# Modulation weights in another order: the head of the load queue, the attention and the merges of a two-block transformer kernel

### What does this kernel compute?

```python
def adaln(cond, w_mod, b_mod):
    return jnp.split(jax.nn.silu(cond) @ w_mod + b_mod, 6, axis=-1)

for i in range(DEPTH):                       # DEPTH = 2, w_mod[i] is 1024 x 6144
    sh1, sc1, gt1, sh2, sc2, gt2 = adaln(c, w_mod[i], b_mod[i])
    csh1, csc1, cgt1, csh2, csc2, cgt2 = adaln(c_ctx[None, :], w_mod[i], b_mod[i])
    update_ctx = i < DEPTH - 1
    x, ctx = mixer_sublayer(x, ctx, (sh1, sc1, gt1), (csh1, csc1, cgt1), lp, rope, update_ctx)
    x = x + gt2 * peer_ffn(modulate(rmsnorm(x, g_norm2[i]), sh2, sc2), ...)
    if update_ctx:
        ctx = ctx + cgt2 * peer_ffn(modulate(rmsnorm(ctx, g_norm2[i]), csh2, csc2), ...)
```

```python
m = (g[:, :, 0] * (a_o @ lp['wb_attn']) + g[:, :, 1] * (fourier_mix(zf) @ lp['wb_fnet'])
     + g[:, :, 2] * (conformer_conv(zc, lp) @ lp['wb_conv']))
return m @ lp['w_out']
```

### What was edited?

At the head of the load queue, `cols` and the first `w_mod` item come first, then the row `crow` (the conditions for VectorE), `const` and `hrow`. ScalarE waits for `cols` alone before its first instruction; TensorE starts its modulation without waiting for `const`. The attention has no products. The context's unused products of layer 1 (16 items, two products each instead of four) are left out, and the 20 whole and 16 single items stand in turns in the lots of the first seven merges. All loads of `w_mod_rows` remain.

```diff
--- before.py
+++ after.py
@@ -10,6 +10,8 @@
 
 
 from contextlib import ExitStack
+
+import itertools
 
 import numpy as np
 
@@ -184,14 +186,17 @@
                 s.mod_pe.append((item("w_mod", 0, i, 4096, "third", i), ring.take(), i))
                 s.mod_pe[i][0].release = ("ring", s.mod_pe[i][1])
                 s.mod_a += mod_items([(0, 4 + 2 * i), (0, 5 + 2 * i)], (4, 5))
-            rest = [(0, i) for i in range(8, 24)] + [(1, i) for i in range(24)]
+            whole = [(0, i) for i in range(12, 24)] + [(1, i) for i in range(8)]
+            alone = [(1, i) for i in range(8, 24)]
+            for j in range(DC - 1):
+                a, b = whole[(20 * j + 6) // 7:(20 * j + 26) // 7], alone[16 * j // 7:16 * (j + 1) // 7]
+                rest.append([it for pair in itertools.zip_longest(a, b) for it in pair if it])
         s.norm1 = ring.take(DC)
         s.zc = item("w_zc", l, 0, 8 * 512, "third", 0)
         s.conv_in = ring.take(4)
         s.zc.release = ("ring", s.conv_in + 3)
         s.wa = [item("w_a", l, i, 4 * 672, "middle", i) for i in range(2)]
-        s.mod_early = mod_items(rest[0:4], (5,))
-        rest = rest[4:]
+        s.mod_early = mod_items([(0, i) for i in range(8, 12)] if l == 0 else [], (5,))
         s.kvq = wide.take(4)
         for it in s.wa:
             it.release = ("wide", s.kvq + 3)
@@ -208,13 +213,10 @@
         s.cv_t = ring.take(s.n)
         s.cv_b = ring.take(2)
 
-        s.mod_b = mod_items(rest[0:2], (4, 5))
-
         def merge_item(j):
             return item("w_m", l, j, 4096, "third", j % 2)
 
         s.merge = [merge_item(0), merge_item(1)]
-        s.mod_b += mod_items(rest[2:8], (4, 5))
 
         N = HEADS * s.n
         s.N = N
@@ -233,7 +235,7 @@
             g = ring.take(2 * BRANCH)
             s.merge[j].release = ("ring", g + 2 * BRANCH - 1)
             s.merge[j] = s.merge[j], g
-            s.mods.append(mod_items(rest[8 + 4 * j:12 + 4 * j], (4, 5)))
+            s.mods.append(mod_items(rest[j] if j < len(rest) else [], (4, 5)))
             if j + 2 < DC:
                 s.merge.append(merge_item(j + 2))
         s.grow1 = grow(s.sets)
@@ -490,6 +492,7 @@
         crow_ready = sem("crow_ready")
         mod_read = sem("mod_read")
         params_in = sem("params_in")
+        cols_in = sem("cols_in")
         x_in = sem("x_in")
         rows_in = sem("rows_in")
         x_out = sem("x_out")
@@ -636,11 +639,7 @@
 
         @block.sync
         def _(sp_e):
-            sp_e.dma_start(const[:], w["const"]).then_inc(params_in, 16)
-            sp_e.dma_start(cols[:], w["cols"]).then_inc(params_in, 16)
-            sp_e.dma_start(hrow[:], w["hrow"].partition_broadcast(P)).then_inc(params_in, 16)
-            crow = grow[:, :, :].rearrange("p s d -> p (s d)")
-            sp_e.dma_start(crow, w["crow"].partition_broadcast(P)).then_inc(crow_in, 16)
+            sp_e.dma_start(cols[:], w["cols"]).then_inc(cols_in, 16)
             def release(it):
                 kind, g = it.release
                 if kind == "ring":
@@ -669,6 +668,11 @@
                         src = w["x"] if t < 2 else w["ctx"]
                         sp_e.dma_start(x[:, t, :], src[(t % 2) * P:(t % 2 + 1) * P, :]).then_inc(x_in, 16)
                 sp_e.dma_start(W(it), w[it.kind][it.l, it.i]).then_inc(weights_in[it.cut, it.at], 16)
+                if it is pl.items[0]:
+                    crow = grow[:, :, :].rearrange("p s d -> p (s d)")
+                    sp_e.dma_start(crow, w["crow"].partition_broadcast(P)).then_inc(crow_in, 16)
+                    sp_e.dma_start(const[:], w["const"]).then_inc(params_in, 16)
+                    sp_e.dma_start(hrow[:], w["hrow"].partition_broadcast(P)).then_inc(params_in, 16)
             for t in range(2):
                 sp_e.wait_ge(x_new, XNEW["ln", 3] - 1 + t)
                 sp_e.dma_start(out[t * P:(t + 1) * P, :], x[:, t, :]).then_inc(x_out, 16)
@@ -730,12 +734,13 @@
                         mm(bank(g0 + h)[:, :], K("ones"), dgrow[:, s, 4 * h:4 * h + 4, :],
                            start=True, stop=True).then_inc(ring_full[(g0 + h) % RING], 1)
 
-            pe.wait_ge(params_in, 48)
             pe.wait_ge(cond_ready, 2)
             for s in L:
                 l, n, T = s.l, s.n, s.n * P
                 for it, g, _ in s.mod_pe:
                     modulation(it, g)
+                if l == 0:
+                    pe.wait_ge(params_in, 32)
                 norm_transposes(s.norm1, XN["norm1", l], 4)
 
                 for j in range(DC):
@@ -1161,7 +1166,7 @@
 
                 act.wait_ge(act_order, v)
 
-            act.wait_ge(params_in, 48)
+            act.wait_ge(cols_in, 16)
             for s_ in range(2):
                 A(cond[:, :, s_], C("c", s_ * DC, DC), ACT.Silu).then_inc(cond_ready, 1)
             act.wait_ge(crow_in, 16)
@@ -1207,6 +1212,7 @@
                         A(grow[:, s_, h * 512:(h + 1) * 512], bank(g0 + h)[:, :], ACT.Copy)\
                             .then_inc(ring_free[(g0 + h) % RING], 1)
 
+            act.wait_ge(params_in, 32)
             act.wait_ge(x_in, 64)
             for s in L:
                 l, n, T = s.l, s.n, s.n * P
@@ -1562,7 +1568,8 @@
             def bc(ap, axis, shape):
                 return ap.unsqueeze(axis).to_broadcast(shape)
 
-            dve.wait_ge(params_in, 48)
+            dve.wait_ge(cols_in, 16)
+            dve.wait_ge(params_in, 32)
 
             dve.wait_ge(sp_ready, 1)
             V.tensor_scalar(sp[:, 16:24], sp[:, 8:16], 1.0, None, ALU.add).then_inc(sp_ready, 1)
@@ -1619,13 +1626,37 @@
                         junk_written[st] = did(V.tensor_tensor(mods, mods, bc(bias, 2, [P, 2, 2]), ALU.add))
 
 
+            def merge_products(lot, b):
+
+                units = [(it, m, st) for it in lot for m in range(2)
+                         for st in range(1 if it.l == 1 and it.i >= DC else 2)]
+                for it, m, st in units[len(units) * b // BRANCH:len(units) * (b + 1) // BRANCH]:
+                    one = it.l == 1 and it.i >= DC
+                    k = m if one else st
+                    if m == 0 and st == 0:
+                        here(dve, it)
+                    need(junk_written[k])
+                    ins = V.tensor_tensor_reduce(junk[k], W(it)[:, m * D:(m + 1) * D], grow[:, st, :], 1.0, 0.0,
+                                                 ALU.mult, ALU.add, mod[:, it.l, 2 * it.i + m, st:st + 1])
+                    if m == 0 or (st == 0 and not one):
+                        junk_written[k] = did(ins)
+                        continue
+                    ins.then_inc(mod_read, 1)
+                    dve.wait_ge(mod_read, it.count)
+                    need(junk_written[0])
+                    sets = 1 if one else 2
+                    bias = C("b_mod", it.l * 6 * DC + 2 * it.i, 2)
+                    mods = mod[:, it.l, 2 * it.i:2 * it.i + 2, 0:sets]
+                    junk_written[k] = did(V.tensor_tensor(mods, mods, bc(bias, 2, [P, 2, sets]), ALU.add))
+
             def scales(l, which):
 
                 gname = ("g_norm1", "g_norm2")[which]
                 sc = 3 * which + 1
+                n = 1 if (l, which) == (1, 1) else 2
                 return did(V.scalar_tensor_tensor(
-                    amod[:, l, which, :, :], mod[:, l, sc * DC:(sc + 1) * DC, :], 1.0,
-                    bc(C(gname, l * DC, DC), 2, [P, DC, 2]), ALU.add, ALU.mult))
+                    amod[:, l, which, :, 0:n], mod[:, l, sc * DC:(sc + 1) * DC, 0:n], 1.0,
+                    bc(C(gname, l * DC, DC), 2, [P, DC, n]), ALU.add, ALU.mult))
 
             def norm_rows(a, b, l, which):
 
@@ -1838,7 +1869,6 @@
                         need(v)
                         V.tensor_scalar(prob[:, j % 3, 0:kk], prob[:, j % 3, 0:kk], rinv[:, j % 4:j % 4 + 1],
                                         None, ALU.mult).then_inc(p_ready, 1)
-                        mod_products(s.mod_b, j, j + 1)
 
                 vs = {}
                 for j in range(DC):
@@ -1861,7 +1891,7 @@
                                 dve.wait_ge(m_ready, DC * l + j + 1)
                             else:
                                 vs[0, j] = did(ins)
-                        mod_products(s.mods[j], (0, 5, 10)[b], (5, 10, 16)[b])
+                        merge_products(s.mods[j], b)
                 if l == 0:
                     need(junk_written[1])
                     v = scales(0, 1)
```

### Where does the old version spend its time?

How to read it: one execution, slowest core, us unless ns; L and a number is a source line. 1 busy time by engine, 2 the same in 40 slices (tenths; PEclk the granted TensorE clock), 3 DMA queues, 4 the chain that set the end, 5 groups by cost and what they waited for, 6 DMA issues and landing times. The chain is left out here.

```text
span 3707.2 us, 34544 instructions
## 1 busy us (share of the span) xinstructions
PE 3072.7 (83%) x9132; PEld 1639.6 (44%) x9132; DVE 2106.4 (57%) x4951; ACT 995.6 (27%) x2925; POOL 1063.8 (29%) x820
## 2 busy tenths in 40 slices
PE   7789999777777777777778997777777889987998
PEld 5454444232332322232245863223322657774676
DVE  5887824677667767677647126776665432214223
ACT  2240012333333333333323112433332300014100
POOL 0000001555555555555520004555555000000000
PEclk9899999999999999999998999999999999997999
DMA  6125524999999999999951339999999424441343
GB/s 254 68 91 204 216 83 176 421 422 422 421 421 422 422 421 422 422 420 421 422 233 46 114 121 387 421 422 422 421 422 422 180 104 153 152 156 42 136 153 114
DMA packets 133022, 1037.41 MB, mean 280 GB/s; under 512 B 14768, under 2 KB 14896, under 8 KB 16304
## 3 DMA queue, kind: packets, MB, share of 16 engines
q0 software_dynamic: 110592, 805.36, 52.3%
q1 hardware_dynamic: 22320, 230.70, 16.5%
HBM read 1034.95 MB, written 1.05 MB: 279 GB/s over the span
## 5 line engine op out<-in xcount | busy, mean ns | idle before, releaser
L984 PE MATMUL wide<-arena 128*128 128x512 f32 x2304 | 1076.1, 611 | 349.0 <-ACT arena L1360 348.9
L1530 POOL DMA_INDIRECT arena<-in_uv_tab,arena x576 | 782.9, 1359 | 644.5 <-PE wide L984 550.9
L2017 DVE CUSTOM_DVE_ANT_0 arena<-arena,xn 128x1024 f32<-128x1024 f32 x576 | 704.4, 1225 | 383.7 <-DMA arena<-in_uv_tab,arena 370.6
L984 PEld LDWEIGHTS wide<-arena 128*128 128x128 f32 x2304 | 418.6, 191 | 978.2 <-ACT arena L1360 555.6
L984 PE MATMUL wide<-hT_b,arena 128*128 128x512 f32 x768 | 359.5, 611 | 119.8 <-ACT arena L1360 119.8
L1351 ACT ACTIVATE arena<-arena 128x2 f32<-128x2 f32 x384 | 78.7, 205 | 1219.7 <-DVE arena L2017 1219.7
L1077 PE MATMUL ring<-hT_b,wbuf 128*128 128x256 f32 x1536 | 343.0, 382 | 2.4 <-ACT hT_b L1374 2.4
L1530 POOL DMA_INDIRECT hT_b<-in_uv_tab,arena x192 | 258.7, 1347 | 229.4 <-PE wide L984 181.4
L1077 PEld LDWEIGHTS ring<-hT_b,wbuf 128*128 128x128 f32 x1536 | 294.7, 192 | 61.8 <-issue 23.2
L2017 DVE CUSTOM_DVE_ANT_0 hT_b<-hT_b,xn 128x1024 f32<-128x1024 f32 x192 | 235.0, 1224 | 149.4 <-DMA hT_b<-in_uv_tab,arena 149.4
L1520 POOL COPY arena<-arena 128x16 uint32 (+1 forms) x48 | 22.0, 459 | 938.0 <-DVE arena L1978 937.7
(11 more groups left out here) (267 smaller groups left out, 3030.6 us busy)
## 6 DMA issues: line engine op xcount, KB each, us to landing
wbuf<-in_w_ffn SPq DMA_DIRECT2D x48, 1536.0 KB, 6.3
wbuf<-in_w_mod_rows SPq DMA_DIRECT2D x44, 1024.0 KB, 5.0
wbuf<-in_w_m SPq DMA_DIRECT2D x16, 2048.0 KB, 8.4
arena<-in_uv_tab,arena POOLq DMA_INDIRECT x576, 12.5
wbuf<-in_w_out SPq DMA_DIRECT2D x4, 2048.0 KB, 7.5
wbuf<-in_w_query SPq DMA_DIRECT2D x4, 2048.0 KB, 7.5
wbuf<-in_lru_in SPq DMA_DIRECT2D x4, 2048.0 KB, 11.5
wbuf<-in_w_a SPq DMA_DIRECT2D x4, 1344.0 KB, 12.0
```

Of the source, the lines that this page charges most:

```text
L984: last = mm(wbank(g)[:, h * 512:(h + 1) * 512], dg[:, k % SLOTS, :], uv[k % SLOTS][:, D + h * 512:D + (h + 1) * 512], start=False, stop=False,
L1530: nc.gpsimd.indirect_dma_start(uv[k % SLOTS], None, w["uv_tab"], bass.IndirectOffsetOnAxis(ap=ixf[:, par, k:k + 1], axis=0))\
L2017: V.tensor_tensor_reduce(u, u, xn[:, t, :], 1.0, 0.0, ALU.mult, ALU.add, dots[:, par, k:k + 1]).then_inc(dot_done, 1)
```

### What were the times without the change?

| what | before |
|---|---|
| time, median of 3 runs | 3708.31 us (3708.05 to 3710.08) |
| the profiled execution: time, span | 3709.0 us, 3707.2 us |
| busy, share of the span | PE 83%, DVE 57%, ACT 27%, POOL 29% |
| mean rate of the loads | 280 GB/s, in the expert stages 420 to 422 GB/s |
| the products of `w_mod_rows` (L1609) | 176, 207.8 us busy, mean 1221 ns of one |
| first product of the head, last of its 16 | starts 19.14 us, ends 44.1 us |
| layer 0's attention, first maximum to last product | 185.1 to 272.1 us |
| layer 0's merges | about 272 to 490 us |

### What was expected?

The prediction took VectorE to pace layer 0's attention and TensorE to bound the merges. Attention -12, merge stalls +4 and head +1.5 us summed to -6.5 us, giving 3701.8 us, range 3693 to 3712 us.

### Faster or slower?

Run time stayed within half a per cent, down by 0.46%.

| | before | after |
|---|---|---|
| time, median | 3708.31 us (3708.05 to 3710.08) | 3690.62 us (3686.21 to 3692.54, 5 runs) |
| profiled execution: time, span | 3709.0 us, 3707.2 us | 3688.27 us, 3686.5 us |
| VectorE busy | 2106.4 us | 2070.6 us |

The medians differ by 17.7 us; the ratio is 0.9954, with a 95% interval of 0.9943 to 0.9965.

A forecast was written before the change was run, and what follows sets the result against it.

The forecast's parts named there:

- the stalls in the merges: Last of the merges: VectorE falls behind by some 2.4 us each merge, giving 4 us of TensorE stalls.
- the gain in the attention: Layer 0's attention: without products about 9.3 us a head instead of 10.8, 12 us less for eight heads.
- The floor: Attention pace without products, from layer 1: score products 2.51 us apart, 3.17 with transposes; about 9.3 us a head.
- its own terms, 3.17, 2.51 and two of 1.75 us: Layer 0's head: full steps from layer 1's spacings, with and without transposed columns, and two half-key steps estimated at 1.75 us.
- The old length: Layer 0's attention before the change, taken as 10.8 us a head.
- 29.7 us for three such items: Merges: three whole items on VectorE, 3 x (4.8 + 5.1) = 29.7 us, against 27.3 us of TensorE.
- two PSUM banks: Merges: two ring banks of slack absorb the first of VectorE's lags of some 2.4 us a merge.
- strongest way to the slower side: Merges: place 4 reloads take 7.5 us, VectorE 37 us a merge, TensorE stalls 25 us: 3723 us; slower 0.11.
- The new order at the head of the load queue: Head: VectorE's chain waits for `const` and `hrow` behind 2 MB more, so it comes 1.5 us later.
- TensorE's modulation: Head: TensorE starts its modulation about 8 us sooner, but VectorE's 16 products end last.

### Why was the prediction wrong?

The forecast was 3701.8 us, within 3693 to 3712 us, and the time is 3690.62 us. The direction was right. The two large terms of the sum were mis-sized, both to the same side: the stalls in the merges, put at 4 us, were nothing, and the gain in the attention, put at 12 us, was more. A third part of the difference lies ahead of the attention.

**The main cause** of the gain is that layer 0's attention lost its 32 products. VectorE, busy 95% there, had set its pace at 11.06 us a head; without them TensorE sets it at 9.22 us. From its first to its last maximum the attention takes 69.2 to 69.6 us in all four kernels that have no products there, 83.9 us in the changed kernel with the products put back, and 86.3 us in the kernel before. With them put back, at the same number of products in all, the time is 3705.6 us instead of 3690.6. With nothing but these products and their loads left out of the kernel before, it is 3693.1 us, against 3706.8 us for that kernel in the same set of runs.

**The attention was to give 12 us; its pace gave 14.6 us, and the traced pair shows 16.8 us.** The floor was nearly right: from the pace of layer 1's attention, which has no products, the forecast took 9.3 us a head (its own terms, 3.17, 2.51 and two of 1.75 us, add up to 9.2), and 9.22 was measured. The old length was wrong. It was taken as 10.8 us a head, which is what the whole stretch, 86.3 us, gives over eight heads. But the first and last head of that stretch are short of instructions (the first has little to wait for, the last transposes no columns for a next one), and a head in the middle took 11.06 us. Six middle heads at 1.84 us, the first at 1.78 and the last, to its last maximum, at 1.74 us make 14.6 us. The other 2.2 us are the two drops of TensorE's clock, 1.14 and 1.05 us, that the attention of before had in its trace: heads of 12.20 and 12.10 us. The windows of before showed a clock of 0.83 at 220 to 230 and at 250 to 260 us, and the forecast didn't price it.

**The merges were to lose 4 us to stalls, and lost none.** From the start of the first product of their gates to that of the last they took 217.6 us before and 217.7 us after. The mechanism was there: the items of four products follow each other in one of the two places of the weight buffer that such items have, and VectorE waited 18 times, 33.4 us in all, at most 4.2 us, for a reload. What was mis-sized is how far it falls behind, and how much of that the banks cover. The forecast had 29.7 us for three such items against 27.3 us of TensorE, 2.4 us of lag a merge. The timeline of VectorE after, around one reload:

```profile
295.46 1.23 DVE L1639 CUSTOM_DVE_ANT_0 arena<-wbuf,grow 128x1024 f32<-128x1024 f32 x1 [2.54 <-DMA wbuf<-in_w_mod_rows]
...
319.38 0.16 DVE L1650 TENSOR_TENSOR mod<-mod,cols 128x4 f32<-128x4 f32 x1
...
324.29 1.23 DVE L1639 CUSTOM_DVE_ANT_0 arena<-wbuf,grow 128x1024 f32<-128x1024 f32 x1 [3.89 <-DMA wbuf<-in_w_mod_rows]
...
440.86 1.22 DVE L1639 CUSTOM_DVE_ANT_0 arena<-wbuf,grow 128x1024 f32<-128x1024 f32 x1 [4.08 <-DMA wbuf<-in_w_mod_rows]
```

From the bias of one item to the first product of the next in its place it took 324.29 - 319.38 = 4.91 us. A cycle of three took 324.29 - 295.46 = 28.83 us, and five merges (440.86 - 295.46) / 5 = 29.1 us each. TensorE takes 288.53 - 261.06 = 27.47 us from a product of one merge to the same one of the next, so VectorE falls behind by 1.6 us a merge instead of 2.4. It also began late to do so, as in the second merge it still waited 1.45 us for TensorE, at 292 us. At the same instruction of the first and of the seventh merge (the timeline of VectorE after) it stood at:

```profile
273.35 0.69 DVE L1882 TENSOR_TENSOR arena<-ring,arena 128x512 f32<-128x512 f32 x1 [1.93 <-PE ring L904]
...
445.68 0.69 DVE L1882 TENSOR_TENSOR arena<-ring,arena 128x512 f32<-128x512 f32 x1
```

That is 172.33 - 6 x 27.47 = 7.5 us behind, the most in these merges. The forecast let two PSUM banks absorb the lag of the first merges. The kernel in which all items have four products shows what the banks cover: 14.6 us of lag before TensorE first stood. In that kernel VectorE needed 31.66 us a merge, the merges took 16.1 us more, and the time rose to 3714.5 us. The forecast's strongest way to the slower side does not follow from its own numbers either: a merge of 37 us for VectorE would be 9.7 us of lag in each of seven, far more stalls than the 25 us that it gave. In the merges VectorE waited at most 4.2 us for a reload.

The Trainium skill (DMA: Bandwidth & Descriptors, section "Anatomy of one DMA") gives, for loads issued by GpSimd, 2.0 us and the bytes over 436 GB/s; for 1 MB that makes an estimate of 4.4 us. The 4.91 us seen here, issued by SyncE and with the wait and the release in it, lie 0.5 us above.

**The new order at the head of the load queue was to cost 1.5 us, and what it cost in time is not shown.** VectorE's 16 products there ended 1.7 us later, near the forecast, but not by its chain alone: the chain of small instructions began 1.0 us later (15.85 instead of 14.89 us), the first product 0.6 us later (19.75 instead of 19.14 us), and the other 1.1 us came from a longer wait for the third item (6.92 instead of 5.86 us). TensorE's modulation began 6.8 us sooner, not 8 (9.49 instead of 16.27 us). With the old order put back the attention began 1.4 us earlier, and the time, 3689.3 us, could not be told from the changed kernel's.

**Ahead of the attention 4.6 us were won back against the kernel before, which the forecast did not have.** By the traces, 0.9 us come from an item in the first convolution stage that no longer had to be waited for: the `w_a` loads (2.75 MB) ahead of it in the queue were issued from 39.5 us on instead of at 43.7 us, because TensorE had read its second `w_mod` item sooner. 1.5 us come from one later reload there that took 4.9 us instead of 6.4. 2.1 us come from TensorE during the Fourier products. The timeline of TensorE before and then after, around the start of the last of four such groups:

```profile
134.63 1.22 PE L778 MATMUL ring<-arena,const 128*128 128x256 f32 x2 [3.47 <-DVE arena L1716]
...
136.50 3.62 PE L773 MATMUL ring<-const,arena 128*128 128x512 f32 x4
```

```profile
134.38 0.67 PE L783 MATMUL ring<-arena,const 128*128 128x256 f32 x2 [0.78 <-ACT arena L1249]
...
135.32 1.88 PE L778 MATMUL ring<-const,arena 128*128 128x512 f32 x4
```

Before, TensorE first waited 3.47 us for a copy of VectorE, and the granted clock was 0.50 from 134 to 140 us; after, it waited 0.78 us there, and the clock was 1.00. The slower reload and the low clock to that extent are in the trace of before alone; in the four other kernels, with the old order at the head or the new, the last Fourier copy comes at 137.7 to 139.4 us, against 142.0 us. One of them is the kernel before with the bare attention, which up to there is the kernel before but for zeros written at the start and two loads of 1 MB: its wait was 2.72 us, the last group took 2.42 us and the copy came at 139.4 us. These two loads don't bring the low clock by themselves: the changed kernel with the products put back issues them too, at 120.5 us (before at 118.9 us), and its last group took 1.88 us.

So the attention's pace is shown for about 14.5 us of the measured 17.7. What is left, some 3 us, is of the size of the differences of clock and waits from one execution to the next, and these runs don't show its cause.

### What carries over to other kernels?

Filler work belongs where its engine has idle time and another engine sets the pace: 32 products cost 15 to 16 us in the attention, where they kept VectorE 95% busy, while the merges, where TensorE is at least 99% busy, took the same 217.7 us with 80 products as with 112. Length per repetition is read in the middle of a loop, from one instruction to the same one a round later. The whole stretch over the number of rounds came out 0.26 us a head too short in the attention, which took 2 us off the forecast, and in the merges 27.2 us instead of 27.47. And a buffer's place has a cycle of its own, use plus reload, to be held against the pace-setter's: here three cycles of 9.6 us fitted a merge of 27.5 us only with slack, and five items of four products did not.

### What did the runs show of the hardware?

The granted clock of TensorE fell to its lower level in the middle of a stretch in which TensorE was 85% busy and stood for at most 1.2 us at a time, twice in 86 us, and each drop cost the loop 1.1 us. The kernel with the products put back had as many gaps (17 waits for VectorE's probabilities, 12.1 us in all, against 16 and 11.7 us) and nearly the same load on TensorE (84%), and no drop in its full heads. In the merges of the kernel with all items whole, waits of TensorE of 2.97, 2.35 and 4.86 us were each followed by eight products that took 5.40 us instead of 3.60. The 22 runs of the kernel before beside the experiments spread over 3703.37 to 3712.85 us, while its first three lay within 3708.05 to 3710.08 us.
